# Places of results split in three, a block and a transfer in halves, the extra count read elsewhere

## The chip, the cores and the metric

The kernel runs on one core of one Trainium2 chip. The metric is the device time of one execution in microseconds. Lower is better.

## What is computed

One inference step of a one-layer decoder, for a prompt of 512 tokens and 8 decode tokens (520 rows of 1024 in all): projections, stick-breaking attention, sparse attention with compressed, selected and window branches, an output projection, and then the part this case is about, a mixture of 16 experts.

```python
x = x + W_out(mixers(rms_norm(x)))        # 520 rows, D_MODEL = 1024
h = rms_norm(x)
# top-1 of 4 groups, then top-2 of 4 experts in the group: every row has 2 experts
x = x + sum(weight[k] * expert[k](h) for k in 2)
# expert(h) = (silu(h @ w_gate) * (h @ w_up)) @ w_down;  w_gate, w_up: 1024 x 512; w_down: 512 x 1024; float32
y = rms_norm(x, norm_final)
```

## The kernel before

Every engine runs its own list of instructions, in an order written out by hand, and waits on semaphores. The engines are PE (matrix products), DVE, ACT, POOL (here: gathers and scatters by index) and SP (here: issues transfers).

The expert stage works through 16 units in a fixed order (`LAST` is unit 15, `LATE` is unit 14). Units 0 and 1 are the first and the last rows of two fixed experts and were prepared in advance; units 2 to 15 are one expert each. A unit has room for a fixed number of rows (`UNITS`: 128, 64, 128, 64, 96, 64, 128, 32, 96, 64, 128, 32, 96, 96, 64, 64). Rows of an expert that don't fit go to "extra" blocks of 128 rows, which a loop at the end works through (`overflow`, L2214): it reads their count from `extra_i` and skips the loop when the count is zero.

A unit `j` passes through these steps. PE turns the rows (`rows_of`), ACT and DVE copy them out of PSUM (`rows_out`, the DVE half on L2509), PE multiplies by w_gate and w_up (`gate_or_up`, L2772; a product of 64 rows or fewer is packed in column groups), ACT takes the exponential (L2405), DVE finishes the gate (`gated`, L2517 to L2519) and multiplies by up (`times_up`, L2525), PE turns the result (`transpose_acts`, L2778), ACT copies it (L2410), PE multiplies by w_down (L2801, for 128 rows L2762), ACT and DVE copy the result out (`y_out`, L2418 and L2608) and ACT stores it to `y_dram`. PE interleaves neighbouring units: gate(j), the turned activations of j-1, up(j), rows of j+1, down(j-1). For units 0 and 1, `two_blocks` (L2731) does gate and up.

Weights come in pieces of 2 MB (`CHUNKS`), three to an expert, into a ring of eight places. SP issues a piece as soon as PE is done with the piece that lay there before (L2294, L2245); the last pieces are, in this order, gate(15), down(14), up(15), down(15).

Between the units DVE has work that isn't any unit's own. After `rows_out(3)` in the turn of unit 2 it runs `extra_blocks` (L2622: how many rows of each expert fit, the list of extra blocks, their count) and `place_results` (L2533: the place of each row's two results in `y_dram`, `y_slots`, and a second table `more_slots`). Every instruction there waits for the one before (`link`).

At the end: POOL waits until the results of units up to 13 are stored and gathers them for five tiles of tokens, two gathers a tile (L2364). The results of units 14 and 15 stay in SBUF and are picked by products (L2934). Before up(15), PE runs products of 32 rows of zeros (`zero_banks`, L2718), which keep nothing. After the last `times_up`, DVE enters `overflow`, and then adds up the tiles: two operations a tile (L2693, L2697; the second writes PSUM and waits until PE has opened the banks with `open_banks`, L2718), PE adds the picked results, ACT sums the squares, DVE scales (L2703), SP stores.

Of the kernel before, what the change touches and what calls it, by code (L numbers as in the profile page):

```python
# [191 lines left out]
def body(nc, ctx, a, out, cf_at, cf_n, cb_at, cb_n):  # L192
    def sb(name, shape, dt=F32):
        return ctx.enter_context(nc.sbuf_tensor(name, shape, dt))
# [1940 lines left out]
    gathered = [view(reg1, 0, [4, D]), view(reg0, 4096, [4, D]), view(reg1, 8192, [2, D])]  # L2135
    gathered_more = view(reg1, 0, [2 * TILES, D])
    y_more = work[:, 1024:2048]
# [5 lines left out]
    row_f = sb("row_f", [P, 2 * TILES])  # L2143
    more_slots = sb("more_slots", [P, TILES, 2], U32)
    use("x", ("idx",), "dve")
# [18 lines left out]
    sg.mark("gain_in", "final", 16)  # L2164
    for n in ("picks", "picks_turned", "picked", "v_all", "v_gathered", "v_added"):
        sg.mark(n, 0)
# [46 lines left out]

    def overflow(eng, one, after=None, first=None):  # L2214

        sg.wait(eng, "extra", 0)
        count = eng.value_load(extra_i[0:1, 2 * EXTRA:2 * EXTRA + 1], min_val=0, max_val=EXTRA)
        with eng.If(count > 0):
            if first:
                first()  # L2220
            with eng.Fori(0, EXTRA) as v:
                with eng.If(v < count):
                    one(v)
            if after:
                after()
# [24 lines left out]
    def expert_sync(sp, kind, key):  # L2250
# [30 lines left out]
        elif kind == "experts":  # L2281
# [6 lines left out]
            for n in range(RING, len(CHUNKS)):  # L2288
                before, j = USED[n - RING]
                if CHUNKS[n] == ("gate", 3):  # L2290
                    sg.wait(sp, "x_dve", ("order",))
                if CHUNKS[n][0] == "gate":
                    next_expert(CHUNKS[n][1])
                sp.wait_ge(sg["e_" + before], freed(j))  # L2294
                load_chunk(sp, n, expert_reg[CHUNKS[n][1]])
                if CHUNKS[n] == ("gate", LATE - 1):
                    sg.wait(sp, "x_dve", ("idx",))
                    sg.wait(sp, "extra", 0)
                    sg.wait(sp, "y_slots", 0)
                    sp.dma_start(gain[:, :], a["norm_final"].rearrange("(o d) -> o d", o=1).partition_broadcast(P).rearrange(  # L2300
                        "p o d -> p (o d)")).then_inc(sg["gain_in"], 16)
            def more(v):
# [7 lines left out]
                sp.sem_inc(sg["v_passed_sp"], 1)  # L2310

            sp.wait_ge(sg["e_down"], finished(LAST))
            def rows_landed():
                for i in SUM_ORDER:
                    sg.wait(sp, f"gathered{i}", i)

            overflow(sp, more, lambda: sp.sem_inc(sg["v_all"], 1), rows_landed)
        elif kind == "final":
# [5 lines left out]
    def expert_gps(pool, kind, key):  # L2324
# [10 lines left out]
        elif kind == "experts":  # L2335
# [31 lines left out]

            def gather_more():
                pool.wait_ge(sg["v_all"], 2)
                for i in range(TILES):  # L2370
                    for k in range(2):
                        nc.gpsimd.indirect_dma_start(gathered_more[0:ROWS[i], 2 * i + k, :], None, y_dram,
                                                     bass.IndirectOffsetOnAxis(ap=more_slots[0:ROWS[i], i, k:k + 1], axis=0)
                                                     ).then_inc(sg["v_gathered"], 16)
                pool.wait_ge(sg["v_added"], 1)
                for i in SUM_ORDER:
                    for k in range(2):
                        nc.gpsimd.indirect_dma_start(gathered_rows(i, k), None, y_dram,
                                                     bass.IndirectOffsetOnAxis(ap=y_slots[0:ROWS[i], i, k:k + 1], axis=0)
                                                     ).then_inc(sg["v_gathered"], 16)  # L2380

            pool.wait_ge(sg["e_rowsT_full"], 2 * LAST)
            overflow(pool, more, gather_more)
    def expert_act(act, link, inverse_rms, kind, key):
# [10 lines left out]
        elif kind == "experts":  # L2395
# [55 lines left out]
            exp_gate(LAST)  # L2451
            y_out(LAST - 1)
            acts_out(LAST)
            y_out(LAST)

            def more(v):
# [7 lines left out]
                A.copy(y_more[:, 0:512], bank[2][:, :]).then_inc(sg["v_y"], 1)  # L2464
            overflow(act, more)
        elif kind == "final":
# [10 lines left out]
    def expert_dve(dve, link, kind, key):  # L2477
# [27 lines left out]
        elif kind == "experts":  # L2505
# [27 lines left out]
            def place_results():  # L2533
# [32 lines left out]
                link(V.tensor_scalar(late, late, float(LATE_ROW), None, ALU.add))  # L2566
                link(V.tensor_copy(y_slots[:, :, :].rearrange("p i k -> p (i k)"), late))
                link(V.tensor_scalar(to, row_f[:, :], float(EXPERT_ROWS - LATE_ROW), None, ALU.is_ge))
                link(V.tensor_tensor(to, to, row_f[:, :], ALU.mult))
                link(V.tensor_scalar(to, to, float(LATE_ROW), None, ALU.add))  # L2570
                V.tensor_copy(more_slots[:, :, :].rearrange("p i k -> p (i k)"), to).then_inc(sg["y_slots"], 1)

# [17 lines left out]

            def add_more():
                dve.wait_ge(sg["v_gathered"], 32 * TILES)
                for i in range(TILES):
                    r, xi = ROWS[i], x[0:ROWS[i], i, :]
                    for k in range(2):
                        link(V.scalar_tensor_tensor(xi, gathered_more[0:r, 2 * i + k, :], weight[0:r, i, k:k + 1], xi,
                                                    ALU.mult, ALU.add))
                V.memset(smi[:, 40:41], 0).then_inc(sg["v_added"], 1)
                dve.wait_ge(sg["v_gathered"], 64 * TILES)

# [20 lines left out]

            def extra_blocks():  # L2622
                le = extra[0:1, 64:64 + 16 * EXTRA].rearrange("p (v e) -> p v e", v=EXTRA)
                prod = extra[0:1, 64 + 16 * EXTRA:64 + 32 * EXTRA].rearrange("p (v e) -> p v e", v=EXTRA)
                ex, tl, rowf = (extra[0:1, 568 + EXTRA * q:568 + EXTRA * (q + 1)] for q in range(3))
# [6 lines left out]
                link(V.tensor_tensor_scan(cum, c["one"].to_broadcast([P, 16]), n, 0.0, ALU.mult, ALU.add))  # L2632

                link(V.tensor_tensor(le, cum[0:1].unsqueeze(1).to_broadcast([1, EXTRA, 16]),
                                     c["iota16"][0:1, 0:EXTRA].unsqueeze(2).to_broadcast([1, EXTRA, 16]), ALU.is_le))
# [24 lines left out]
            for j in range(2, NE):  # L2660
                gated(j)
                times_up(j)
                if j < LAST:
                    rows_out(j + 1)
                if j > 2:
                    y_out(j - 1)
                if j == 2:
                    extra_blocks()
                    place_results()
                if 5 <= j < 5 + TILES:  # L2670
                    picked_out(j - 5)
                if 4 <= j < 4 + TILES:
                    pick_rows(j - 4)
                if j == 4 + TILES:
                    V.memset(pick_more, 0.0)
            def more(v):
# [10 lines left out]
                V.tensor_copy(y_more[:, 512:D], bank[6][:, :]).then_inc(sg["v_y"], 1)  # L2687
            overflow(dve, more, add_more)
        elif kind == "final":
# [34 lines left out]

    def two_blocks(u, which, e):

        r0, n, _, _ = unit_blocks(u)[e]
        w, at_ = FF * n // P, FF * r0 // P
        for k in range(KD):
            for rows, h in column_groups(n):  # L2730
                ins = nc.tensor.matmul(hidden_to(u, which)[rows, at_:at_ + w], rowsT[u][:, k, r0:r0 + n],  # L2731
                                       chunk(("gate", "up")[which], e)[:, k, h * w:(h + 1) * w], start=(k == 0), stop=(k == KD - 1))
        return ins

    def expert_pe(pe, kind, key):
# [13 lines left out]
        elif kind == "experts":  # L2749
# [9 lines left out]
            def product(out_bank, lhs, rhs):  # L2759
                n = len(lhs)  # L2760
                for k in range(n):
                    ins = T.matmul(out_bank[:, :], lhs[k], rhs[k], start=(k == 0), stop=(k == n - 1))  # L2762
                return ins

            def gate_or_up(j, which, sem):
# [83 lines left out]
            sort_ids()  # L2849
            two_blocks(1, 1, 1).then_inc(sg["e_up"], 1)  # L2850
            pe.wait_ge(sg["e_act"], 1)
            transpose_acts(0, 4, sg["e_actT_full"])
            wait_chunk(pe, "down", 0)
            pe.wait_ge(sg["e_actT"], 1)
# [31 lines left out]
            pe.wait_ge(sg["picked"], TILES)  # L2886
            for _ in range(5):
                zero_banks(0, True, True)
            gate_or_up(LAST, 1, sg["e_up"])
            pe.wait_ge(sg["e_act"], NE)  # L2890
# [20 lines left out]
            def open_again():  # L2911
                for i in OPEN_FIRST:
                    ins = open_banks(i)
                ins.then_inc(sg["v_all"], 1)
                pe.wait_ge(sg["v_added"], 1)

# [3 lines left out]

            overflow(pe, more, open_again, close_banks)
        elif kind == "final":
# [380 lines left out]
```

## Time and profile before

| | |
|---|---|
| median of 3 runs | 748.8 us |
| lowest and highest of them | 748.26 and 754.77 us |
| the profiled execution's own time | 754.83 us |
| its span, first to last instruction | 753.0 us |
| its mean granted PE clock | 0.979 |

The rows further down come from the profiled execution, in us from the start of its span. It took 1.83 us more than its span.

### The profile page before, as it was taken

The numbers are of one execution on the slowest core, as the hardware profiler recorded it, in microseconds if no ns is written. First come the engines' busy times: TensorE is split into PE (matmuls) and PEld (weight loads), VectorE is DVE, ScalarE is ACT, GpSimd is POOL, SyncE is SP. The second block draws the span as 40 slices with busy tenths as digits, with TensorE's granted clock in tenths as the row PEclk, the third lists the DMA queues.
The fourth block names the chain that finished last, engine by engine and source line by source line (L and its number), as shares of the span: only waits on it lengthen the run. The fifth ranks groups of instructions, "written<-read, shape, count | busy, mean of one in ns | idle before, by whom it ended". The sixth has DMA issues, their size and how long they took to land.

```text
span 753.0 us, 13606 instructions
## 1 busy us (share of the span) xinstructions
PE 700.6 (93%) x5261; PEld 384.8 (51%) x5261; DVE 343.3 (46%) x770; ACT 216.2 (29%) x557; POOL 125.2 (17%) x174
## 2 busy tenths in 40 slices
PE   7969999999999979979989999989899999999975
PEld 3446456444554445545545654744464564566531
DVE  6422004594223465665775665614823442422228
ACT  1111101122311656657657831010111111101104
POOL 0111000120000533243253241111000100000050
PEclk9998999999999999999999999999999999999999
DMA  8265991676757530000000259999999999999994
GB/s 293 79 193 153 273 365 50 232 239 220 232 176 207 200 126 1 1 3 1 1 29 1 86 165 380 361 335 359 387 330 382 399 406 398 397 401 404 411 331 156
DMA packets 101524, 172.55 MB, mean 229 GB/s; under 512 B 22926, under 2 KB 40686, under 8 KB 101427
## 3 DMA queue, kind: packets, MB, share of 16 engines
q1 hardware_dynamic: 79714, 142.83, 53.3%
q10 hardware_dynamic: 18656, 20.35, 8.0%
q0 software_dynamic: 3088, 8.49, 3.3%
q8 instruction: 43, 0.70, 0.4%
q14 instruction: 23, 0.18, 0.1%
HBM read 151.78 MB, written 22.98 MB: 232 GB/s over the span
## 4 chain that ended last, share of the span: by engine, by line
PE 72%; DVE 7%; SPq 5%; ACT 4%; issue 4%; another core or an unknown queue 3%; DMA 3%; ACTq 0%; POOL 0%; DVEq 0%
PE bank L2772 15%; PE bank L3262 14%; PE bank L2009 7%; PE bank L2801 7%; PE bank L3245 6%; SPq L1192 4%; PE bank L1947 4%; PE bank L1926 3%; PE bank L1805 2%; PE bank L1960 2%; PE bank L2762 2%; DMA pages<-page_table 1%; PE bank L3266 1%; PE bank L2061 1%
## 5 line engine op out<-in xcount | busy, mean ns | idle before, releaser
L3262 PE MATMUL bank<-reg 128*128 128x512 f32 (+1 forms) x352 | 148.5, 568 | 0.8 <-DVE reg L3197 0.4
L2772 PE MATMUL bank<-reg,qreg 128*32 128x128 f32 (+2 forms) x1136 | 109.1, 346 | 1.4 <-DMA reg<-w_up 0.8
L3262 PEld LDWEIGHTS bank<-reg 128*128 128x128 f32 x352 | 65.4, 195 | 59.3 <-issue 55.6
L2772 PEld LDWEIGHTS bank<-reg,qreg 128*32 128x32 f32 (+2 forms) x1136 | 64.5, 128 | 43.6 <-issue 27.2
L1291 POOL TENSOR_SCALAR reg<-reg,st,gates 128x128 f32<-128x128 f32 (+3 forms) x64 | 41.4, 657 | 184.4 <-DVE st L1579 184.3
L3245 PE MATMUL bank<-cf,reg 128*128 128x128 f32 (+1 forms) x384 | 61.5, 279 | 9.8 <-DVE rt L1770 5.0
L2009 PE MATMUL bank<-reg 128*128 128x512 f32 x128 | 62.8, 613 | 0.4 <-DVE x L1691 0.3
L3245 PEld LDWEIGHTS bank<-cf,reg 128*128 128x128 f32 (+1 forms) x384 | 41.9, 142 | 29.7 <-issue 24.1
L3096 ACT ACTIVATE work<-bank 128x128 f32<-128x128 f32 (+5 forms) x107 | 40.8, 411 | 45.2 <-PE bank L3245 43.8
L3200 DVE COPY work<-bank 128x128 f32<-128x128 f32 (+4 forms) x55 | 22.8, 428 | 50.1 <-PE bank L3245 50.1
L1575 DVE TENSOR_REDUCE st<-bank 128x2 f32<-128x256 f32 (+3 forms) x32 | 26.3, 822 | 42.2 <-PE bank L1928 42.1
L2343 POOL DMA_INDIRECT work<-h_rows,ids x14 | 13.6, 970 | 182.9 <-PE bank L2820 128.0
L1406 ACT ACTIVATE reg<-bank,st 128x128 f32<-128x128 f32 (+3 forms) x64 | 33.2, 525 | 27.9 <-DVE st L1575 27.7
L1947 PE MATMUL bank<-work,vreg 128*64 128x128 f32 x480 | 37.7, 288 | 2.3 <-DVE work L3200 2.3
L2517 DVE TENSOR_SCALAR work<-work 128x256 f32<-128x256 f32 (+3 forms) x16 | 5.4, 335 | 74.8 <-ACT work L2405 74.8
L3063 POOL TENSOR_TENSOR reg<-reg,cf 128x128 f32<-128x128 f32 (+5 forms) x30 | 15.4, 533 | 144.5 <-ACT reg L3153 136.5
L1947 PEld LDWEIGHTS bank<-work,vreg 128*64 128x64 f32 x480 | 25.9, 139 | 24.5 <-issue 21.7
L2518 DVE RECIPROCAL work<-work 128x256 f32<-128x256 f32 (+3 forms) x16 | 36.0, 2253 | 0.6
L2801 PE MATMUL bank<-reg,work 128*32 128x256 f32 (+1 forms) x256 | 33.1, 478 | 2.9 <-ACT work L2410 2.9
L2009 PEld LDWEIGHTS bank<-reg 128*128 128x128 f32 x128 | 22.2, 194 | 17.0 <-issue 16.1
L2418 ACT COPY work<-bank 128x512 f32<-128x512 f32 (+1 forms) x16 | 9.0, 560 | 72.1 <-PE bank L2801 51.8
L3153 ACT COPY reg<-bank 128x512 f32<-128x512 f32 (+1 forms) x20 | 11.0, 548 | 63.9 <-PE bank L3262 63.9
(379 smaller groups left out, 944.9 us busy)
## 6 DMA issues: line engine op xcount, KB each, us to landing
reg<-w_up SPq DMA_DIRECT2D x13, 2048.0 KB, 15.0
reg<-w_gate SPq DMA_DIRECT2D x12, 2048.0 KB, 14.4
reg<-w_down SPq DMA_DIRECT2D x9, 2048.0 KB, 17.6
reg<-w_in ACTq DMA_DIRECT2D x16, 512.0 KB, 5.8
vreg<-w_down SPq DMA_DIRECT2D x4, 2048.0 KB
expert_rows<-vreg SPq DMA_DIRECT2D x14, 512.0 KB, 6.4
reg<-cache_sb_k SPq DMA_DIRECT2D x16, 256.0 KB, 4.2
reg<-cache_sb_v SPq DMA_DIRECT2D x16, 256.0 KB, 4.3
```

The costliest lines, as they stand in the source:

```text
L1192: sp.dma_start(dst[64 * pg:64 * pg + 64, l], src[:, l]).then_inc(sg[f"pair{q % PAIRS}"], 16)
L1291: ins = G.tensor_scalar(prob, prob, w[:, e:e + 1], gate[:, e:e + 1], ALU.mult, ALU.mult)
L1406: nc.scalar.activation(prob_of(key, e)[:, 0:n], at(ring, key)[:, 0:n], ACT.Exp, bias=st[:, top:top + 1], accum_out=st[:, col:col + 1]).the ...
L1575: V.tensor_reduce(st[:, top:top + 2], psum[:, 2:4, 0:n], AX.X, ALU.max, negate=True).then_inc(sg["arg"], 1)
L1947: ins = T.matmul(to[64 * e:64 * e + 64, :], v, probT[:, turn_at[key] % 3, e, k * P:(k + 1) * P], start=(k == 0 and b != WIN), stop=(k == i ...
L2009: ins = T.matmul(at(ring, ("wout", i, group))[0:r, :], chunks_of(i)[:, part, 0:r], w_out[group // 2][:, k, 512 * half:512 * half + 512], s ...
L2518: link_loop(V.reciprocal(s_, s_), 3 * j + 2)
L2772: ins = T.matmul(to[rows, at_:at_ + w], rowsT[b][:, k, r0:r0 + n], w_[:, k, h * w:(h + 1) * w], start=(k == 0), stop=(k == KD - 1))
L2801: ins = T.matmul(to[rows, at_:at_ + w], actsT[j % 2][:, 4 * r0 // P + k % per, a0:a0 + n], w_[:, k, w * h:w * h + w], start=(k == 0), stop ...
L3096: ins = nc.scalar.activation(dst, src, ACT.Copy, scale=scale)
L3245: ins = nc.tensor.transpose(dst, src, ident[0:src.shape[0], 0:src.shape[0]])
L3262: ins = nc.tensor.matmul(at("m", ("proj", n))[:, 0:w], hT[:, k, i * P:(i + 1) * P], win[:, pos % 2, k, 0:w], start=(k == 0), stop=(k == KD ...
```

## The change

- DVE: `extra_blocks` is cut in two. Its first nine lines become `sizes_by_rank` and stay in the turn of unit 2. The rest runs in the turn of unit 3, after `rows_out(4)`; `place_results` runs after that, behind `y_out(2)`. The table `more_slots`, its four instructions, and the second gather and addition for extra blocks are gone.
- PE, unit 1: the second block's up product runs its first four of eight steps, then the turned activations of unit 0, then the other four steps.
- The piece up(15) comes in two transfers of 1 MB with a semaphore each; PE starts on the first half.
- Six pairs of zero products stand before up(15), where there were five.
- The count of extra blocks is read into a register earlier: on DVE ahead of the last `times_up`, on ACT ahead of the last `acts_out`, on PE ahead of up(15), on SP ahead of the wait for the last down product. On POOL the place is the same.

```diff
+    def extra_count(eng):
+        sg.wait(eng, "extra", 0)
+        return eng.value_load(extra_i[0:1, 2 * EXTRA:2 * EXTRA + 1], min_val=0, max_val=EXTRA)
-    def overflow(eng, one, after=None, first=None):
-        sg.wait(eng, "extra", 0)
-        count = eng.value_load(extra_i[0:1, 2 * EXTRA:2 * EXTRA + 1], min_val=0, max_val=EXTRA)
+    def overflow(eng, count, one, after=None, first=None):
         with eng.If(count > 0):
...
+                if CHUNKS[n] == ("up", LAST):
+                    src = a["w_up"][0, bass.ds(expert_reg[LAST], 1)].rearrange("o (k p) f -> p (o k) f", p=P)
+                    sp.dma_start(chunk("up", LAST)[:, 0:KD // 2, :], src[:, 0:KD // 2, :]).then_inc(sg["half_up"], 16)
+                    sp.dma_start(chunk("up", LAST)[:, KD // 2:KD, :], src[:, KD // 2:KD, :]
+                                 ).then_inc(sg[f"slot{HOME['up', LAST]}"], 16)
...
-                V.tensor_copy(more_slots[:, :, :].rearrange("p i k -> p (i k)"), to).then_inc(sg["y_slots"], 1)
+                V.tensor_copy(y_slots[:, :, :].rearrange("p i k -> p (i k)"), late).then_inc(sg["y_slots"], 1)
...
             for j in range(2, NE):
                 gated(j)
+                if j == LAST:
+                    count = extra_count(dve)
                 times_up(j)
                 if j < LAST:
                     rows_out(j + 1)
+                if j == 2:
+                    sizes_by_rank()
+                if j == 3:
+                    extra_blocks()
                 if j > 2:
                     y_out(j - 1)
-                if j == 2:
-                    extra_blocks()
+                if j == 3:
                     place_results()
...
+            def last_up():
+                to = hidden_to(LAST, 1)
+                (r0, n, e, _), = unit_blocks(LAST)
+                w, w_ = FF * n // P, chunk("up", e)
+                pe.wait_ge(sg["half_up"], 16)
+                for k in range(KD):
+                    if k == KD // 2:
+                        wait_chunk(pe, "up", e)
+                    for rows, h in column_groups(n):
+                        ins = T.matmul(to[rows, 0:w], rowsT[LAST % 2][:, k, 0:n], w_[:, k, h * w:(h + 1) * w],
+                                       start=(k == 0), stop=(k == KD - 1))
+                ins.then_inc(sg["e_up"], 1)
...
-            two_blocks(1, 1, 1).then_inc(sg["e_up"], 1)
+            two_blocks(1, 1, 1, range(0, KD // 2))
             pe.wait_ge(sg["e_act"], 1)
             transpose_acts(0, 4, sg["e_actT_full"])
+            two_blocks(1, 1, 1, range(KD // 2, KD)).then_inc(sg["e_up"], 1)
...
-            for _ in range(5):
+            for _ in range(6):
                 zero_banks(0, True, True)
-            gate_or_up(LAST, 1, sg["e_up"])
+            count = extra_count(pe)
+            last_up()
```

## Rows read from the trace of the kernel before

**Rows 1.** The page: span, and its part 1.

```profile
span 753.0 us, 13606 instructions
PE 700.6 (93%) x5261; PEld 384.8 (51%) x5261; DVE 343.3 (46%) x770; ACT 216.2 (29%) x557; POOL 125.2 (17%) x174
```

**Rows 2.** Stretches: us; busy (count) by engine; granted clock; DMA share, GB/s.

```profile
495.00:507.00 12.00, 10.99 (x66) 3.97 (x66) 0.00 (x0) 0.78 (x2) 0.00 (x0) 0.86 0.92 299
550.60:568.00 17.40, 17.40 (x193) 10.54 (x189) 7.70 (x11) 2.58 (x6) 0.97 (x1) 1.00 0.93 318
568.00:595.00 27.00, 27.00 (x180) 12.48 (x180) 10.81 (x22) 2.89 (x6) 1.90 (x2) 1.00 1.04 398
680.00:709.60 29.60, 29.60 (x361) 16.82 (x358) 8.17 (x11) 3.02 (x7) 0.00 (x0) 1.00 1.04 407
...
543.45:546.86 3.41, 3.38 (x16) 2.17 (x18) 0.53 (x1) 0.00 (x0) 0.00 (x0) 0.50 1.05 408
```

**Rows 3.** Tile w_gate at 689.3: gate(15)'s transfer, issue and landing.

```profile
L2245 SPq DMA_DIRECT2D reg<-w_gate x1: 1714/1714/1714, 689.3 to 689.3; - x1
DMA to landing us min/median/max: 18.6/18.6/18.6
```

**Rows 4.** Timeline, PE, unit 4: start, us, instruction, [idle before <- releaser].

```profile
543.48 7.21 PE L2772 MATMUL bank<-qreg 128*64 128x256 f32 x96 [2.61 <-DVE qreg L2509]
550.99 5.56 PE L2772 MATMUL bank<-reg,qreg 128*64 128x256 f32 x96
```

**Rows 5.** Timeline, DVE, units 2 and 3.

```profile
525.12 0.42 DVE L2617 TENSOR_TENSOR gain<-gain,cf 128x256 f32<-128x256 f32 x1
528.38 0.36 DVE L2634 TENSOR_TENSOR gain<-gain,cf 1x208 f32<-1x208 f32 x1
532.43 0.15 DVE L2546 SCALAR_TENSOR_TENSOR gain<-expert,slot_f 128x10 f32<-128x10 f32 x1
539.84 0.17 DVE L2571 CAST more_slots<-gain 128x10 uint32<-128x10 f32 x1
542.83 0.55 DVE L2509 COPY qreg<-bank 128x384 f32<-128x384 f32 x1
```

**Rows 6.** Timeline, all engines, from 490.

```profile
490.53 1.96 PE L2731 MATMUL bank<-qreg 128*32 128x128 f32 x64
492.01 1.07 POOL L2343 DMA_INDIRECT work<-h_rows,ids  x1 [10.37 <-DVE ids L2612]
492.42 0.65 PE L2778 MATMUL bank<-cf,work 128*128 128x128 f32 x4
494.82 0.59 ACT L2410 COPY work<-bank 128x512 f32<-128x512 f32 x1 [12.86 <-remote]
495.55 5.35 PE L2801 MATMUL bank<-reg,work 128*64 128x512 f32 x16 [2.48 <-ACT work L2410]
503.60 3.65 PE L2801 MATMUL bank<-vreg,work 128*64 128x512 f32 x16
```

**Rows 7.** Timeline, PE, from 709.

```profile
709.86 3.67 PE L2772 MATMUL bank<-reg,qreg 128*64 128x256 f32 x32
717.48 2.33 PE L2718 MATMUL bank<-cb,wr 32*128 32x512 bf16 x10
720.63 5.36 PE L2772 MATMUL bank<-reg,qreg 128*64 128x256 f32 x32 [0.83 <-DMA reg<-w_up]
```

**Rows 8.** Timeline, DVE, from 728.

```profile
728.04 0.42 DVE L2525 TENSOR_TENSOR work<-work,bank 128x256 f32<-128x256 f32 x1 [11.35 <-remote]
729.60 1.28 DVE L2693 SCALAR_TENSOR_TENSOR x<-reg,weight,x 128x1024 f32<-128x1024 f32 x1 [1.14 <-issue]
732.28 1.29 DVE L2697 SCALAR_TENSOR_TENSOR bank<-reg,weight,x 128x1024 f32<-128x1024 f32 x1 [1.40 <-remote]
748.60 1.28 DVE L2703 SCALAR_TENSOR_TENSOR x<-bank,small,gain 128x1024 f32<-128x1024 f32 x1 [0.24 <-ACT small L2474]
```

**Rows 9.** Timeline, POOL, the last of ten gathers.

```profile
730.71 0.98 POOL L2364 DMA_INDIRECT reg<-expert_rows,y_slots  x1 [0.30 <-issue]
```

More of the change, by code:

```diff
@@ L2135, in body @@
     gathered = [view(reg1, 0, [4, D]), view(reg0, 4096, [4, D]), view(reg1, 8192, [2, D])]
-    gathered_more = view(reg1, 0, [2 * TILES, D])
     y_more = work[:, 1024:2048]
@@ L2143, in body @@
     row_f = sb("row_f", [P, 2 * TILES])
-    more_slots = sb("more_slots", [P, TILES, 2], U32)
     use("x", ("idx",), "dve")
@@ L2164, in body @@
     sg.mark("gain_in", "final", 16)
-    for n in ("picks", "picks_turned", "picked", "v_all", "v_gathered", "v_added"):
+    for n in ("picks", "picks_turned", "picked", "v_all", "v_gathered", "half_up"):
         sg.mark(n, 0)
@@ L2294, in expert_sync @@
                 sp.wait_ge(sg["e_" + before], freed(j))
-                load_chunk(sp, n, expert_reg[CHUNKS[n][1]])
+                if CHUNKS[n] == ("up", LAST):
[3 more added lines that the diff above has]
+                                 ).then_inc(sg[f"slot{HOME['up', LAST]}"], 16)
+                else:
+                    load_chunk(sp, n, expert_reg[CHUNKS[n][1]])
                 if CHUNKS[n] == ("gate", LATE - 1):
@@ L2310, in more @@
                 sp.sem_inc(sg["v_passed_sp"], 1)
+            count = extra_count(sp)
             sp.wait_ge(sg["e_down"], finished(LAST))
@@ L2315, in rows_landed @@
                     sg.wait(sp, f"gathered{i}", i)
-            overflow(sp, more, lambda: sp.sem_inc(sg["v_all"], 1), rows_landed)
+            overflow(sp, count, more, lambda: sp.sem_inc(sg["v_all"], 1), rows_landed)
         elif kind == "final":
@@ L2366, in expert_gps, with gather_again @@
                                                  ).then_inc(sg[f"gathered{i}"], 16)
-            def gather_more():
+            def gather_again():
                 pool.wait_ge(sg["v_all"], 2)
[L2370 to L2375, printed above, removed]
                 for i in SUM_ORDER:
@@ L2382, in expert_gps @@
             pool.wait_ge(sg["e_rowsT_full"], 2 * LAST)
-            overflow(pool, more, gather_more)
+            overflow(pool, extra_count(pool), more, gather_again)
     def expert_act(act, link, inverse_rms, kind, key):
@@ L2452, in expert_act @@
             y_out(LAST - 1)
+            count = extra_count(act)
             acts_out(LAST)
@@ L2464, in more @@
                 A.copy(y_more[:, 0:512], bank[2][:, :]).then_inc(sg["v_y"], 1)
-            overflow(act, more)
+            overflow(act, count, more)
         elif kind == "final":
@@ L2566, in place_results @@
                 link(V.tensor_scalar(late, late, float(LATE_ROW), None, ALU.add))
[L2567 to L2570, printed above, removed]
-                V.tensor_copy(more_slots[:, :, :].rearrange("p i k -> p (i k)"), to).then_inc(sg["y_slots"], 1)
+                V.tensor_copy(y_slots[:, :, :].rearrange("p i k -> p (i k)"), late).then_inc(sg["y_slots"], 1)
             def pick_rows(i):
@@ L2589, in picked_out, with gathered_again @@
                 ins.then_inc(sg["picked"], 1)
-            def add_more():
+            def gathered_again():
                 dve.wait_ge(sg["v_gathered"], 32 * TILES)
[L2593 to L2599, printed above, removed]
             def y_out(j):
@@ L2620, in by_rank, with sizes_by_rank @@
                 link(V.tensor_reduce(to, eq, AX.X, ALU.add))
[L2622 to L2625, printed above, removed]
+            def sizes_by_rank():
                 by_rank(size, c["size16"])
@@ L2632, in extra_blocks @@
                 link(V.tensor_tensor_scan(cum, c["one"].to_broadcast([P, 16]), n, 0.0, ALU.mult, ALU.add))
+            def extra_blocks():
+                le = extra[0:1, 64:64 + 16 * EXTRA].rearrange("p (v e) -> p v e", v=EXTRA)
+                prod = extra[0:1, 64 + 16 * EXTRA:64 + 32 * EXTRA].rearrange("p (v e) -> p v e", v=EXTRA)
+                ex, tl, rowf = (extra[0:1, 568 + EXTRA * q:568 + EXTRA * (q + 1)] for q in range(3))
                 link(V.tensor_tensor(le, cum[0:1].unsqueeze(1).to_broadcast([1, EXTRA, 16]),
@@ L2687, in more @@
                 V.tensor_copy(y_more[:, 512:D], bank[6][:, :]).then_inc(sg["v_y"], 1)
-            overflow(dve, more, add_more)
+            overflow(dve, count, more, gathered_again)
         elif kind == "final":
@@ L2723, in open_banks, with two_blocks @@
         return zero_banks(i, True, False)
-    def two_blocks(u, which, e):
+    def two_blocks(u, which, e, ks=range(KD)):
         r0, n, _, _ = unit_blocks(u)[e]
         w, at_ = FF * n // P, FF * r0 // P
-        for k in range(KD):
+        for k in ks:
             for rows, h in column_groups(n):
@@ L2914, in open_again @@
                 ins.then_inc(sg["v_all"], 1)
-                pe.wait_ge(sg["v_added"], 1)
             def close_banks():
@@ L2919, in close_banks @@
                     zero_banks(i, False, True)
-            overflow(pe, more, open_again, close_banks)
+            overflow(pe, count, more, open_again, close_banks)
         elif kind == "final":
```

## The prediction

> **What bounds the kernel now.** I read the page first: PE is busy for 93% of the span [rows 1], so an idle PE is what to look for, and in the expert stage there are few gaps. Then the windows view, stretch by stretch: from 550 on PE is busy for all of each stretch, and the transfers run at about 400 GB/s from 568 on, but only at 299 and 318 GB/s in two stretches ahead of that [rows 2]. So two things run nearly level: PE, and the stream of weights. The timelines show where PE gives time away. At unit 4 it waits 2.61 us for DVE's copy on L2509 and then takes 7.21 us for the gate block, where the up block of the same unit, with as many products, takes 5.56 us [rows 4]; in that stretch the granted clock is 0.50, the 1.2 GHz level, and the engine stood idle just before [rows 2]. At 493 it waits 2.48 us for ACT's copy, and the 64-row down block behind that takes 5.35 us, where the next one takes 3.65 us [rows 6]. At the end it waits 0.83 us for the piece up(15) [rows 7]. From 732.28 the chain is DVE's: fourteen operations of about 1.28 us to 749.9, nearly without a gap [rows 8].
>
> The profiled execution took 754.83 us, 6.0 us over the median of 748.8 and level with the slowest of the three runs. The sum is made in the profiled execution and its difference is taken off the median; that the runs scatter by 6 us is a reason to keep the range wide. About 1% (7.5 us) is what a measurement of this kernel can tell from no change.
>
> **Part 1, places of results in three.** Between L2509 at 525.12 and L2509 at 542.83 DVE ran the sizes (528.38 - 525.12 = 3.26 us), the extra blocks (532.43 - 528.38 = 4.05 us), the places (to 540.01, 7.58 us) and then gate and up of unit 3 [rows 5]. PE stood at unit 4 until that last copy. Afterwards only the sizes stand ahead of the copy, so it runs some 7 us earlier, before PE is through with down(2), and PE's 2.61 us are gone. With the wait goes the slow spell: 7.21 - 5.56 = 1.65 us. Together 4.26 us; the bounds are 2.61 (the clock falls all the same) and 4.26, and I take 4.26, since all other blocks that follow at once run at the higher level. The moved work costs nothing on PE: extra blocks (4.05 us) run beside down(2), and the places, less four instructions of 0.2 us, 6.8 us, beside gate(4) and up(4), which take 5.6 us each. What is late next is gate and multiplication of unit 4 on DVE, behind the places: 2.8 us for unit 3 (from 540.01 to 542.83 [rows 5]), by the width some 3.5 to 4 us for unit 4. They end near the end of up(4), and PE needs them only after down(3) and gate(5). If that cover went, PE would wait there for the difference.
>
> **Part 2, unit 1's up block in halves.** PE ran the whole block (1.96 us), then the turned activations (0.65 us) [rows 6]. Now half of the block, 0.98 us, goes behind them: ACT can start up to 1 us earlier, and PE has 1 us of its own work while ACT copies (0.59 us). But ACT's start at 494.82 was not at PE's recorded end, 493.07: the signal came 1.75 us late, while POOL issued two gathers (from 492.01), and the profile gives its origin as remote [rows 6]. If the signal is on time, down of unit 0 starts at 493.1 in place of 495.55 and the slow spell (5.35 - 3.65 = 1.70 us) goes too: 4.1 us. If it is as late as now, ACT's copy ends only at 494.7: 0.8 us. Between the two, with the late signal but no slow spell: 2.5 us, which I take; PE is then idle for 1.6 us, less than in any of the waits that a slow spell followed but the last [rows 4, 6, 7].
>
> So PE leads by 4.26 + 2.5 = 6.8 us (bounds 3.4 and 8.4).
>
> **Can the weights follow?** gate(15) was issued at 689.3 and landed 18.6 us later, at 707.9; PE took it at 709.86 [rows 3, 7]. The slack there is 1.9 us, and at up(15) it is nothing. A lead over 1.9 us reaches the end only if the stream comes earlier too. It can where it was not full: at 318 in place of 398 GB/s, 17.4 us lose 3.5 us; at 299, 12 us lose 3.0 us [rows 2]. SP issues a piece when PE frees its place, so the lead fills these gaps: all of 3.5 us, as the lead there is larger, and half of 3.0 us, since the lead there is only part 2's. Bounds 0 and 6.5 us, value 5.0 us. With 1.9 us of slack that lets 6.9 us through: PE's 6.8 us just pass.
>
> The Trainium skill (DMA: Bandwidth & Descriptors, section Where 436 GB/s comes from) gives about 358 GB/s as what a core gets from HBM, and says that this side binds. By that there would be little to recover: 318 is near it, and the sum would be that of the second case below. The rows show 398 and 407 GB/s over 27 and 30 us [rows 2], so here the measurement decides against it.
>
> **Part 3, last up in two transfers, six pairs.** PE's zero products cost one pair more, 2.33 / 5 = 0.47 us [rows 7]; they lie ahead of the piece, on PE's own path only if PE is later than the stream. They end at 719.81 + 0.47 - 6.8 = 713.5. The first half of the piece (1 MB, 2.6 us at 400 GB/s) lands at 713.0, the second at 720.6 - 5.0 = 715.6. The first four steps take 1.85 us (half of 3.67 [rows 7]) and end at 715.4, the others end at 717.5, or at 719.2 if a slow spell falls there as it did before. Recorded before: 726.0. So up(15) ends 6.8 to 8.5 us earlier. One more issue on SP (some 0.4 us) waits behind a full queue anyway.
>
> **Part 4, the count.** Behind the last `times_up` DVE stood 1.14 us before L2693 [rows 8]; the load of the count is most of it. Now it runs while DVE waits for up(15). But 1.40 us of waiting followed at L2697, so that at most 0.9 us comes out, and only if PE's signal for the opened banks comes sooner; I take 0. On PE, ACT and SP the read lies beside waits or queued products: 0.
>
> **The end.** DVE's L2525 began 2.05 us after PE's recorded end of up(15), and L2697 at 732.28, 0.6 us after POOL's last gather (731.69) [rows 8, 9]; both waits are marked remote, and both lie in POOL's ten gathers. I keep that lateness. The gathers start when unit 13 is stored, so they move with PE's lead, 6.8 us; up(15) moves by no less. The fourteen operations from L2697 on stay as they are. Sum: -6.8 us, 754.83 to 748.0; off the median, 742.0 us. With the bounds: a lead of 3.4 gives 745.4, a lead of 8.4 gives 740.4.
>
> **The rivals.**
> - The weights don't come earlier: the stream was at its limit all the time, and the low stretches are small packets. Then PE's lead shrinks to the slack, 1.9 us, and the split piece adds up to 1 us: 1.5 to 3 us of gain, 746.5. For it: landing slack falls to nothing by the end [rows 3, 7]. Against it: the two low stretches [rows 2].
> - It doesn't do what it says: PE's signals stay late beside POOL's gathers and slow spells turn up elsewhere, or the unprofiled runs, 6 us shorter, don't have these waits. 748.5.
> - Slower: PE waits for every one of the last pieces, and the clock stays at the lower level from up(15) through the last down block and the final products. A slow spell costs 1.65 to 1.70 us [rows 4, 6]; three are 5.1 us, less 1.5 us: 752.4. It decides if the stream gains under 2 us and PE idles more than it works between pieces. Against it: a 64-row piece takes PE 3.67 us [rows 7] of the 5.3 us that 2 MB take at 400 GB/s.
>
> **How the numbers follow.** Forecast 0.64, weights 0.20, no effect 0.10, slower 0.06. Predicted 742.0. The range takes the forecast's bounds, the second case and part of the third: 739.8 to 748.6. Faster by over 1% means under 741.3: two in five of the forecast's cases, and a little for a longer lead, 0.28. Slower by over 1% needs a fifth spell and more: 0.04. Within 1%: 0.68.
>
> **What would show it.** In the profile after: no wait on L2509 at unit 4 and gate(4) near 5.5 us; the first down block at about 3.65 us and starting by 494.8; the stretch to 568 near 400 GB/s; L2772's last group at about 718 in two parts; L2697 near 725.5, and DVE's chain unchanged behind it. The prediction is wrong if PE's waits for w_up or w_gate turn up from unit 13 on and grow to several us, or if POOL's gathers start no earlier than 715.

## The result, and the profile after

The changed kernel takes 746.31 us (median of 21 runs, 741.98 to 749.84), the kernel before on the same chip 749.42 us (21 runs, 745.91 to 754.77). The ratio is 0.9957, 95% interval 0.9941 to 0.9973: 3.1 us less, where 6.8 us less was forecast. The time lies in the range and on the right side; less than half of the forecast gain is there.

The profiled execution of the kernel after took 748.01 us, 1.7 us over its median. That of before took 754.83 us, level with the slowest of its 21 runs, 5.4 us over its median. So the two profiled executions do differ by 6.8 us, and that agreement is worth nothing: most of it is in the one of before.

The page of the kernel after:

```profile
span 746.2 us, 13609 instructions
...
PE 700.9 (94%) x5263; PEld 384.5 (52%) x5263; DVE 342.6 (46%) x766; ACT 216.3 (29%) x557; POOL 125.1 (17%) x174
```

PE, timeline of the kernel after (start, us, instruction, idle time before it and what ended it). L2812 is the down block, L2783 gate and up, L2716 the zero products, L2772 the new up(15):

```profile
494.82 3.65 PE L2812 MATMUL bank<-reg,work 128*64 128x512 f32 x16
538.37 5.56 PE L2783 MATMUL bank<-qreg 128*64 128x256 f32 x96
...
544.23 5.56 PE L2783 MATMUL bank<-reg,qreg 128*64 128x256 f32 x96
...
698.55 5.52 PE L2812 MATMUL bank<-qreg,work 128*64 128x512 f32 x48 [1.18 <-DMA qreg<-w_down]
...
708.51 3.65 PE L2812 MATMUL bank<-vreg,work 128*64 128x512 f32 x16 [0.47 <-DMA vreg<-w_down]
712.09 2.76 PE L2716 MATMUL bank<-cb,wr 32*128 32x512 bf16 x12
714.78 3.67 PE L2772 MATMUL bank<-reg,qreg 128*64 128x256 f32 x32
...
721.91 6.61 PE L2812 MATMUL bank<-reg,work 128*64 128x512 f32 x16 [1.44 <-DMA reg<-w_down]
```

The first three rows answer to [rows 4, 6]: the wait for DVE and both slow blocks (those at the 1.2 GHz level) are gone (5.56 us for gate(4), 3.65 us for the first down block). In the rest the releaser is a transfer: PE now waits for down(13), down(14) and down(15), where before it waited once, for up(15) [rows 7].

DVE and POOL, timelines of the kernel after. L2512 is the copy at which PE stood, L2570 the last of the places, L2528 `times_up`, L2691 the first addition, L2695 the second of a tile, L2372 the gathers (first and last of ten):

```profile
531.59 0.56 DVE L2512 COPY qreg<-bank 128x384 f32<-128x384 f32 x1 [0.31 <-PE bank L2831]
...
545.69 0.17 DVE L2570 CAST y_slots<-gain 128x10 uint32<-128x10 f32 x1
...
718.50 0.42 DVE L2528 TENSOR_TENSOR work<-work,bank 128x256 f32<-128x256 f32 x1 [7.30 <-PE bank L2772]
723.04 1.28 DVE L2691 SCALAR_TENSOR_TENSOR x<-reg,weight,x 128x1024 f32<-128x1024 f32 x1 [4.12 <-DMA reg<-expert_rows,y_slots]
...
729.90 1.29 DVE L2695 SCALAR_TENSOR_TENSOR bank<-reg,weight,x 128x1024 f32<-128x1024 f32 x1 [0.57 <-PE bank L2716]
...
741.80 1.28 DVE L2701 SCALAR_TENSOR_TENSOR x<-bank,small,gain 128x1024 f32<-128x1024 f32 x1 [0.43 <-ACT small L2477]
```

```profile
714.16 0.96 POOL L2372 DMA_INDIRECT reg<-expert_rows,y_slots  x1 [42.80 <-issue]
...
725.44 1.01 POOL L2372 DMA_INDIRECT reg<-expert_rows,y_slots  x1 [0.30 <-issue]
```

L2512 now runs 6.8 us before gate(4), and the places lie beside gate(4) and up(4). At the end the releasers marked remote [rows 8] are gone; the first addition waits for the landing of the first gather. `times_up` follows PE's end of up(15) (718.45) by 0.05 us, where it was 2.05 us before.

Stretches of the kernel after (us; busy and count by engine; granted clock; DMA share, GB/s):

```profile
495.00:507.00 12.00, 11.54 (x98) 4.73 (x100) 1.76 (x3) 1.54 (x3) 1.31 (x2) 1.00 1.01 349
...
544.23:602.34 58.11, 58.11 (x493) 30.92 (x492) 24.75 (x54) 7.17 (x16) 3.89 (x4) 1.00 1.04 397
...
682.34:708.40 26.06, 24.52 (x237) 12.81 (x227) 5.13 (x9) 3.10 (x8) 0.00 (x0) 1.00 1.04 411
...
721.07:727.90 6.83, 5.99 (x14) 1.92 (x16) 4.79 (x4) 0.00 (x0) 4.16 (x5) 0.50 0.91 314
```

The stream of weights is even from up(4) on, at 397 to 411 GB/s; the hole of 318 GB/s [rows 2] is closed. PE is the engine with idle time now (24.52 of 26.06 us). In the last row PE is at the 1.2 GHz level behind its wait for down(15), and the last down block takes 6.61 us in place of 3.65 us.

### The profile page after: what moved, and what is told of

Its sections match the earlier page's. It is cut to its first block, busy times and chain, and to the rows that moved or that the text cites. A ratio compares the mean times of both kernels' runs of the same rounds, so it can differ in the third digit from the quotient of the medians.

```text
span 746.2 us, 13609 instructions
## 1 busy us (share of the span) xinstructions
PE 700.9 (94%) x5263; PEld 384.5 (52%) x5263; DVE 342.6 (46%) x766; ACT 216.3 (29%) x557; POOL 125.1 (17%) x174
## 4 chain that ended last, share of the span: by engine, by line
PE 75%; SPq 8%; DMA 5%; ACT 4%; DVE 4%; issue 3%; POOL 0%; DVEq 0%; ACTq 0%
PE bank L2783 15%; PE bank L3274 13%; PE bank L2009 7%; PE bank L2812 6%; PE bank L3257 6%; SPq L1192 5%; PE bank L1947 3%; PE bank L1926 3%; DMA reg<-w_down 3%; PE bank L2760 3%; PE bank L1805 2%; PE bank L1960 2%; PE bank L2729 2%; DMA pages<-page_table 1%; PE bank L2946 1%
## 5 line engine op out<-in xcount | busy, mean ns | idle before, releaser
L2783 PE MATMUL bank<-reg,qreg 128*32 128x128 f32 (+2 forms) x1104 | 103.8, 341 | 0.6 <-ACT qreg L2401 0.6
L2783 PEld LDWEIGHTS bank<-reg,qreg 128*32 128x32 f32 (+2 forms) x1104 | 61.5, 126 | 40.4 <-issue 25.7
L2009 PE MATMUL bank<-reg 128*128 128x512 f32 x128 | 64.8, 631 | 0.4 <-DVE x L1691 0.3
L2812 PE MATMUL bank<-reg,work 128*32 128x256 f32 (+1 forms) x256 | 34.3, 488 | 1.9 <-DMA reg<-w_down 1.4
L2420 ACT COPY work<-bank 128x512 f32<-128x512 f32 (+1 forms) x16 | 9.0, 560 | 77.9 <-PE bank L2812 57.6
```

The lines of the kernel that those rows point to most:

```text
L2009: ins = T.matmul(at(ring, ("wout", i, group))[0:r, :], chunks_of(i)[:, part, 0:r], w_out[group // 2][:, k, 512 * half:512 * half + 512], s ...
L2783: ins = T.matmul(to[rows, at_:at_ + w], rowsT[b][:, k, r0:r0 + n], w_[:, k, h * w:(h + 1) * w], start=(k == 0), stop=(k == KD - 1))
L2812: ins = T.matmul(to[rows, at_:at_ + w], actsT[j % 2][:, 4 * r0 // P + k % per, a0:a0 + n], w_[:, k, w * h:w * h + w], start=(k == 0), stop ...
```

## The experiments

Every kernel was timed in five rounds against the kernel before on the same chip, in three groups: e1 to e4, e5 to e8, e9 and e10. To compare profiles I count from the first product of the expert stage (units 0 and 1, at 473.69 in the profile of before), since what lies ahead of it scatters by up to 3 us (473.31 to 476.36). In us from there: the start of up(4), which tells PE's lead; POOL's first gather; the end of DVE's last operation.

| kernel | up(4) | first gather | end | ratio to before, 95% interval |
|---|---|---|---|---|
| before, the profile of the prediction | 77.30 | 245.84 | 276.19 | |
| e1, before again | 73.55 | 242.28 | 269.90 | 1.0000 [0.9987, 1.0013] |
| e2, part 1 alone | 69.19 | 238.92 | 267.25 | 0.9969 [0.9951, 0.9987] |
| e3, part 2 alone | 72.85 | 241.53 | 268.95 | 0.9995 [0.9980, 1.0010] |
| e4, part 3's transfers alone | 73.56 | 242.06 | 269.99 | 1.0007 [0.9986, 1.0027] |
| after | 68.50 | 238.43 | 267.36 | 0.9957 [0.9941, 0.9973] |
| e5, after again | 68.50 | 238.59 | 267.08 | 0.9976 [0.9956, 0.9996] |
| e6, after, part 1's order undone | 70.36 | 239.26 | 268.30 | 0.9996 [0.9977, 1.0015] |
| e7, after, down(15) in two | 68.50 | 237.94 | 266.41 | 0.9969 [0.9951, 0.9987] |
| e8, after, no zero products | 68.49 | 239.27 | 269.62 | 0.9973 [0.9954, 0.9992] |
| e9, after, half of down(12) | 68.56 | 238.18 | 265.45 | 0.9927 [0.9905, 0.9949] |
| e10, before, half of down(12) | 73.56 | 242.22 | 269.80 | 0.9999 [0.9982, 1.0015] |

**e1, the kernel before once more** (no edit).

> The kernel before, unchanged, to get a second profile of it. Theory A (one execution's accidents): the late signals of PE beside POOL's gathers (1.75 us at 493, 2.05 us at the last multiplication, some 2.7 us at the first opened banks) belong to the execution that was profiled and not to the kernel, so here they are absent or elsewhere, the multiplication follows PE's end by about 0.1 us, and the execution is 3 to 6 us shorter than 754.8. Theory B (the kernel's own): they stand at the same places with the same sizes, and the execution takes 754 us or so. By both the ratio to the kernel before is 1.000 within its interval.

Measured: 749.06 us against 749.31; span of the profile 748.0 us, 5.0 us less than in the first profile of the same kernel. PE, then ACT and DVE, in this profile (L2801 down, L2772 gate and up, L2410 and L2525 the copy and `times_up`, L2693 the first addition):

```profile
494.78 3.65 PE L2801 MATMUL bank<-reg,work 128*64 128x512 f32 x16 [0.77 <-ACT work L2410]
...
541.00 7.25 PE L2772 MATMUL bank<-qreg 128*64 128x256 f32 x96 [2.60 <-DVE qreg L2509]
...
718.30 5.36 PE L2772 MATMUL bank<-reg,qreg 128*64 128x256 f32 x32 [0.93 <-DMA reg<-w_up]
```

```profile
494.05 0.59 ACT L2410 COPY work<-bank 128x512 f32<-128x512 f32 x1 [10.98 <-PE bank L2778]
...
723.77 0.42 DVE L2525 TENSOR_TENSOR work<-work,bank 128x256 f32<-128x256 f32 x1 [9.52 <-PE bank L2772]
725.96 1.28 DVE L2693 SCALAR_TENSOR_TENSOR x<-reg,weight,x 128x1024 f32<-128x1024 f32 x1 [1.77 <-DMA reg<-expert_rows,y_slots]
```

The stall and the slow block at unit 4 are there again, to 0.04 us. The late signals are not: ACT starts 0.03 us after PE's end (493.36 + 0.66 = 494.02) and not 1.75 us after it [rows 6], the first down block takes 3.65 us and not 5.35, and DVE follows up(15) by 0.11 us, not 2.05. The 3.77 us between the stage's start and gate(2) (36.38 against 32.61 us) and 2.7 us between POOL's first gather and the end (30.35 against 27.62 us) belonged to that one execution. None of the eleven other profiles (after, and e1 to e10) has such a late signal of PE. Why that execution had them stays open.

**e2, part 1 alone**, on the kernel before:

```diff
-            def extra_blocks():
...
+            def sizes_by_rank():
...
+            def extra_blocks():
...
+                if j == 2:
+                    sizes_by_rank()
+                if j == 3:
+                    extra_blocks()
                 if j > 2:
                     y_out(j - 1)
-                if j == 2:
-                    extra_blocks()
+                if j == 3:
                     place_results()
```

> Only the places in three parts, all else as before (the second table of places is still made, four instructions more on DVE). Theory A: this is the part that carries the gain; the wait of 2.6 us at unit 4 and its slow spell are gone, and of the 4.3 us that this gives PE the stream of weights lets 2 to 3 us through to the end: -0.3 to -0.4%. Rival (the stream is full): PE's lead is waited away at the last pieces, under -0.1%.

Measured: 747.02 us, ratio 0.9969, 2.3 us less (1.0 to 3.7). PE at gate(4):

```profile
539.66 5.56 PE L2776 MATMUL bank<-qreg 128*64 128x256 f32 x96
```

No wait and no slow block: up(4) starts 4.36 us sooner than in e1 (73.55 to 69.19), against the forecast term of 4.26. Of this, 3.36 us are left at the first gather and 2.65 us at the end.

**e3, part 2 alone**:

```diff
-    def two_blocks(u, which, e):
+    def two_blocks(u, which, e, ks=range(KD)):
...
-        for k in range(KD):
+        for k in ks:
...
-            two_blocks(1, 1, 1).then_inc(sg["e_up"], 1)
+            two_blocks(1, 1, 1, range(0, KD // 2))
             pe.wait_ge(sg["e_act"], 1)
             transpose_acts(0, 4, sg["e_actT_full"])
+            two_blocks(1, 1, 1, range(KD // 2, KD)).then_inc(sg["e_up"], 1)
```

> Only unit 1's up block in halves around the turned activations. Theory A: without a late signal the wait ahead of the first down block shrinks from some 0.9 us to nothing; with the slow spell mostly absent either way the gain is 0 to 1 us, under 0.15%. Rival (as predicted): 2.5 us of lead, of which 1.9 us of slack and the stream let 2 us through: -0.25%.

Measured: 748.96 us, ratio 0.9995, no difference that can be told. In the timeline of PE and ACT around the second half:

```profile
492.91 1.08 PE L2731 MATMUL bank<-qreg 128*32 128x128 f32 x32
493.01 0.59 ACT L2410 COPY work<-bank 128x512 f32<-128x512 f32 x1 [10.11 <-PE bank L2778]
...
493.92 3.65 PE L2801 MATMUL bank<-reg,work 128*64 128x512 f32 x16
```

The half block covers ACT's copy, as it should; the wait that it covers is 0.77 us (e1), not 2.48 us, and the lead is 73.55 - 72.85 = 0.70 us. The forecast term was 2.5 us.

**e4, part 3's transfers alone**:

```diff
-                load_chunk(sp, n, expert_reg[CHUNKS[n][1]])
+                if CHUNKS[n] == ("up", LAST):
+                    src = a["w_up"][0, bass.ds(expert_reg[LAST], 1)].rearrange("o (k p) f -> p (o k) f", p=P)
+                    sp.dma_start(chunk("up", LAST)[:, 0:KD // 2, :], src[:, 0:KD // 2, :]).then_inc(sg["w_first"], 16)
+                    sp.dma_start(chunk("up", LAST)[:, KD // 2:KD, :], src[:, KD // 2:KD, :]
+                                 ).then_inc(sg[f"slot{HOME['up', LAST]}"], 16)
+                else:
+                    load_chunk(sp, n, expert_reg[CHUNKS[n][1]])
...
+            def last_up():
...
-            gate_or_up(LAST, 1, sg["e_up"])
+            last_up()
```

> Only the last up piece in two transfers, products begun on the first half. Theory A: up(15) ends up to 1.8 us earlier, but the last down piece and the gathers land no earlier, so 0 to 1.5 us, -0.1 to -0.2%. Rival: the gathers of tile 0 (8.5 us from their issue to their landing) set the end already, and the gain is nothing.

Measured: 749.92 us, ratio 1.0007. PE at up(15) and at the last down block:

```profile
717.09 3.67 PE L2780 MATMUL bank<-reg,qreg 128*64 128x256 f32 x32
...
724.84 5.35 PE L2820 MATMUL bank<-reg,work 128*64 128x512 f32 x16 [1.99 <-DMA reg<-w_down]
```

The block of up(15) runs without a wait at the higher level, as forecast. But the next piece comes no sooner: the wait and the slow block move one piece on, to down(15). Nothing is gained.

**e5, the kernel after once more** (no edit).

> The changed kernel, unchanged, for a second profile and a second ratio. Theory A: again no late signal, ratio about 0.996 to the kernel before, and at the end the first addition waits for the gather of tile 0 and the last down block for its weights, as in the first profile of it. If the wait for the last down piece (1.44 us, then 6.6 us for a 3.65 us block) was an accident of that profile, it is shorter here.

Measured: 747.03 us against 748.86, ratio 0.9976. The two measurements of the change overlap (0.9941 to 0.9973 and 0.9956 to 0.9996): 1.8 to 3.1 us. In the profile PE waits 1.15 us for down(13) and 2.42 us for down(15).

**e6, the kernel after with the order of part 1 undone** (the table `more_slots` stays out):

```diff
+                if j > 2:
+                    y_out(j - 1)
                 if j == 2:
                     sizes_by_rank()
-                if j == 3:
                     extra_blocks()
-                if j > 2:
-                    y_out(j - 1)
-                if j == 3:
                     place_results()
```

> The changed kernel with sizes, extra blocks and places all in unit 2 again, all else as changed. Theory A (part 1 alone carries the gain): 0.999 to 1.000 of the kernel before, with the wait of 2.6 us at unit 4 and its slow spell back. Rival (the other parts add 1 us or more): 0.997 to 0.9985.

Measured: 748.37 us, ratio 0.9996: without the order of part 1 there is no gain to measure. At gate(4):

```profile
539.02 5.56 PE L2781 MATMUL bank<-qreg 128*64 128x256 f32 x96 [1.78 <-DVE qreg L2512]
```

The wait is back, 0.82 us shorter than in e1, about the four instructions of `more_slots`, and this time no slow block follows it. Its profile still ends 1.6 us ahead of e1's, while its ratio gives 0.3 us (-1.1 to 1.7): they agree only at the edge of the interval.

**e7, the kernel after with down(15) in two transfers**, the block begun on the first:

```diff
+                elif CHUNKS[n] == ("down", LAST):
+                    src = a["w_down"][0, bass.ds(expert_reg[LAST], 1)].rearrange("o (k p) f -> p (o k) f", p=P)
+                    sp.dma_start(chunk("down", LAST)[:, 0:2, :], src[:, 0:2, :]).then_inc(sg["w_first"], 16)
+                    sp.dma_start(chunk("down", LAST)[:, 2:4, :], src[:, 2:4, :]
+                                 ).then_inc(sg[f"slot{HOME['down', LAST]}"], 16)
...
+                    if half and k == 2:
+                        half()
...
-            finish_down(LAST)
...
+            pe.wait_ge(sg["w_first"], 32)
+            down_block(LAST, 0, half=lambda: wait_chunk(pe, "down", LAST)).then_inc(sg["e_down"], 1)
```

> The changed kernel with the last down piece in two transfers of 1 MB as well, the last down block begun on the first. If that piece's landing is what now ends last, the block starts up to 1.5 us earlier and the end comes 0.5 to 1.5 us earlier: 0.9940 to 0.9950 of the kernel before. Rival (the gather of tile 0 sets the end, 14 operations of DVE behind it): no change against the changed kernel, 0.9957.

Measured: 746.50 us, ratio 0.9969, against 0.9976 for the kernel after on the same chip: not to be told apart. PE at down(13) and at the two halves of the last block:

```profile
695.74 5.52 PE L2819 MATMUL bank<-qreg,work 128*64 128x512 f32 x48 [0.80 <-DMA qreg<-w_down]
...
717.76 1.94 PE L2819 MATMUL bank<-reg,work 128*64 128x512 f32 x8
720.61 1.94 PE L2819 MATMUL bank<-reg,work 128*64 128x512 f32 x8 [0.91 <-DMA reg<-w_down]
```

The block is done at 722.55 - 473.31 = 249.24 us of the stage, against 252.79 us in the profile after (728.52 - 475.73). The end moves by 0.7 to 0.95 us, as DVE's chain behind the gathers sets it; of this, 0.5 to 0.65 us stand already at the first gather (237.94 against 238.43 and 238.59), which the edit doesn't touch.

**e8, the kernel after without the six pairs of zero products**:

```diff
-            for _ in range(6):
+            for _ in range(0):
                 zero_banks(0, True, True)
```

> The changed kernel without the six pairs of zero products ahead of up(15). If they only fill PE's wait for the first half of the piece: PE waits there instead, a slow spell may follow, up(15) ends within 2 us of where it did, and since the first addition waits 4 us for the gather of tile 0 anyway, the time is the same within 0.1%. Rival (they keep the clock up through the end): 1 to 2 us slower, 0.997 to 0.998 of the kernel before.

Measured: 747.79 us, ratio 0.9973, equal to the kernel after. PE at the second half of up(15) and at the last down block:

```profile
717.38 1.95 PE L2772 MATMUL bank<-reg,qreg 128*64 128x256 f32 x16 [2.09 <-DMA reg<-w_up]
...
724.68 6.49 PE L2812 MATMUL bank<-reg,work 128*64 128x512 f32 x16 [3.34 <-DMA reg<-w_down]
```

PE now waits 2.09 us where it spent 2.76 us on zeros; the pairs lie in a wait for weights and cost nothing. The profile ends later than those of the kernel after (269.62 us), but it is of the slowest of the twelve runs, 750.67 us, and is 0.7 to 0.8 us behind already at the first gather.

**e9 and e10, half of the piece down(12) left out**, on the kernel after and on the kernel before:

```diff
+                elif CHUNKS[n] == ("down", 12):
+                    src = a["w_down"][0, bass.ds(expert_reg[12], 1)].rearrange("o (k p) f -> p (o k) f", p=P)
+                    sp.dma_start(chunk("down", 12)[:, 0:2, :], src[:, 0:2, :]).then_inc(sg[f"slot{HOME['down', 12]}"], 16)
```

> The changed kernel, but the piece down(12) is transferred only by half (1 MB in place of 2 MB); PE multiplies the other half with what the place held before, so unit 12's results are wrong and their time is not. 1 MB is about 2.6 us at the 398 GB/s of the middle stretch. Theory 1 (part of the lead from parts 1 and 2 is waited away for the weights): PE's wait of 1.15 to 1.18 us for down(13) in the two profiles of the changed kernel goes to 0, the stretch from up(4) to POOL's first gather falls from 170.0 to about 168.7 us, as long as it is in the kernel before; the wait of 1.4 to 2.4 us for down(15) goes too or shrinks below 0.5 us. The ratio to the kernel before is 0.993 to 0.996. Theory 2 (the lead is lost on the way of unit 13's stores and POOL's gathers, whatever the weights do): the wait for down(13) goes, but the first gather follows up(4) by 169.9 us or more all the same, and the ratio stays at that of the changed kernel, 0.9957 to 0.9976.

> The kernel before, but the piece down(12) is transferred only by half (1 MB in place of 2 MB); PE multiplies the other half with what the place held before. Theory 1 (before, PE sets the pace up to gate(15), and only up(15) behind it waits for weights): no wait ahead of up(15) changes, the stretch from up(4) to POOL's first gather stays at 168.6 us within 0.3, and only the 0.9 us wait for up(15) goes; the ratio is 0.998 to 1.001. Theory 2 (the weights set the pace of the whole last third in the kernel before as well): the first gather comes over 1 us earlier after up(4), and the ratio is 0.996 or lower.

Measured: e9 744.44 us, ratio 0.9927 [0.9905, 0.9949]; e10 749.59 us, ratio 0.9999 [0.9982, 1.0015]. The same 1 MB less is worth nothing in the kernel before and brings the kernel after from 0.9957 and 0.9976 to 0.9927 (its interval still touches that of the first of the two, between 0.9941 and 0.9949). PE in e9 at up(13), down(13) and down(15):

```profile
676.02 5.56 PE L2786 MATMUL bank<-reg,qreg 128*64 128x256 f32 x96 [0.91 <-DMA reg<-w_up]
...
695.92 5.52 PE L2815 MATMUL bank<-qreg,work 128*64 128x512 f32 x48
...
718.27 3.65 PE L2815 MATMUL bank<-reg,work 128*64 128x512 f32 x16 [0.53 <-DMA reg<-w_down]
```

PE in e10 at the same down(13), at up(15) and at down(15):

```profile
702.06 5.52 PE L2805 MATMUL bank<-qreg,work 128*64 128x512 f32 x48
...
717.77 3.67 PE L2776 MATMUL bank<-reg,qreg 128*64 128x256 f32 x32
...
723.46 3.65 PE L2805 MATMUL bank<-reg,work 128*64 128x512 f32 x16
```

In e9 the wait for down(13) is gone and that for down(15) is 0.53 us at the higher level. One number of the expectation missed: the first gather follows up(4) by 169.62 us, not 168.7, because in this profile PE waited 0.91 us for up(13), a piece issued ahead of the shortened one. So the wait had turned up further ahead rather than vanished; the gain came from the pieces behind. In e10 the wait for up(15) goes (for down(15) there was none in e1), the first gather follows up(4) by 168.66 us, as in e1 (168.73), and the end moves by 0.1 us. The first addition comes 1.6 us sooner than in e1 (724.78 - 475.44 = 249.34 against 725.96 - 474.99 = 250.97 us), but the chain of work that ended last runs through POOL's gathers and waits for a later one; no piece of weights is on it.

## Why the prediction was right in its direction and wrong in its size

**Part 1 (4.26 us): right.** The wait and the slow block went together, 4.36 us of lead in e2, and e6, where the order is undone, loses the gain. What e2 gains, 0.9969, can't be told from the whole change (0.9957 and 0.9976). The work that was moved costs PE nothing (544.23, up(4), without a wait, and busy for all of the 58.11 us from there).

**Part 2 (2.5 us): wrong, mis-sized.** The step "with the late signal but no slow spell: 2.5 us, which I take" measured 0.70 us. I took a signal that came 1.75 us late, and the 5.35 us block behind it, for what the kernel does. e1 shows neither. PE's real lead is 73.55 - 68.50 = 5.05 us, not 6.8.

**"With 1.9 us of slack that lets 6.9 us through: PE's 6.8 us just pass": wrong.** The pieces came sooner, but by half of the 5.0 us. The landing of down(13) shows it; the first two lines are of the kernel after, the others of e1 (issue and its length in ns, then us to landing):

```profile
L2246 SPq DMA_DIRECT2D qreg<-w_down x1: 4867/4867/4867, 679.1 to 679.1; - x1
...
DMA to landing us min/median/max: 19.4/19.4/19.4
```

```profile
L2245 SPq DMA_DIRECT2D qreg<-w_down x1: 4891/4891/4891, 681.3 to 681.3; - x1
...
DMA to landing us min/median/max: 18.9/18.9/18.9
```

679.1 + 19.4 - 475.7 = 222.8 us after the stage's start, against 681.3 + 18.9 - 475.0 = 225.2 in e1: 2.4 us sooner by these rounded rows. PE began down(13) in e1 at 701.61, 1.4 us after the landing. So 2.4 + 1.4 = 3.8 us of the 5.05 could pass, and PE waits for the rest: 1.18 us at 698.55. The slack that counted was the 1.4 us of down(13), not the 1.9 us of gate(15), a later piece. Half of 3.0 us was to come out of the 299 GB/s at 495 to 507 [rows 2]; e1 moved 359 GB/s there and the kernel after 349, so there was nothing to fill. That hole too belonged to the one execution. The other one, taken at 3.5 us, is the kernel's own: in the 17.4 us from 0.39 us ahead of up(4) on, e1 shows 319 GB/s again and the kernel after 401. Of these 3.5 us, 2.4 arrive at down(13); why not all stays open.

**The end ("I keep that lateness", "so they move with PE's lead", "The fourteen operations from L2697 on stay as they are"): wrong.** The gathers come 3.7 to 3.85 us sooner, the end 2.5 to 2.8 us (table, after and e5 against e1). So 0.9 to 1.3 us are lost behind the first gather. There PE waits 1.44 to 2.42 us for down(15), with a last down block at the lower level (6.61 and 5.35 us), and the first addition follows the first gather by 8.88 and 9.23 us, in e1 by 8.69. The sum had no term for down(15), and it is this piece that now sets the end. The chain of work that ended last, in the kernel after (start, us, what; L2420 is ACT's copy of the last down product, L2716 opens banks, L2946 adds the picked results):

```profile
700.03 21.75 DMA reg<-w_down
...
721.91 6.63 PE bank L2812 x16
...
728.55 0.59 ACT work L2420
...
729.20 1.03 PE bank L2716 x4
730.23 5.65 PE bank L2946 x24
```

The same chain in e1 comes from the second gather:

```profile
718.54 7.40 DMA reg<-expert_rows,y_slots
...
725.96 1.30 DVE x L2693
```

In e5 it comes from down(15) again; in e7, where the block starts on half of the piece, from the gathers. e9 is the test of the weights as a whole: with the stream 1 MB shorter, the lead of 5 us reaches the end nearly whole, 269.90 - 265.45 = 4.45 us in the profile and 5.5 us by the medians (3.8 to 7.1). That the weights take what is missing is shown; how much of it each of the late waits costs by itself is not.

**Parts 3 and 4 (nothing on the sum): right.** up(15) runs in 3.67 us without a wait, `times_up` and the gathers come as the rows above show, and neither e4 nor e8 moves the time. The count, on its own, was not tried.

So the sum reads: 4.36 and 0.70, together 5.05 us of lead in place of 6.8, less 2.2 to 2.5 us that the weights take back; 2.5 to 2.8 us in the profiles, 1.8 and 3.1 us by the two medians. The result lies at the time of the first rival (746.5 us), but not by its mechanism: before, the stream was not at its limit all the time (319 GB/s at up(4) in e1), and PE's lead brought it there. The Trainium skill (DMA: Bandwidth & Descriptors, Where 436 GB/s comes from) puts what a core gets from HBM at about 358 GB/s. The trace differs: the stretches after show 397 to 411 GB/s over 58 and 26 us. That the stream has a limit which binds does hold here, but the measured figure is the higher one.

## What to carry to other kernels

Before terms are read from a profile, set its own time beside the runs: where it is the slowest of them, look for waits whose origin is remote or whose signal comes well after the recorded end, and price the edit without them; a second profile of the unchanged kernel shows whether they come again. Where an engine and a stream of transfers run level, an engine's lead is worth the slack at the first piece that comes late plus what the stream itself gains, so look up that piece's landing first, and the last piece's, which may come to set the end. To find out which of the two binds, shorten one transfer in both kernels: what gains nothing before and much after is the new bound.

## What the runs showed of the hardware

- In one of twelve profiles signals of PE came 1.59 to 2.80 us after the recorded end of the product, at two places (492 to 495 and 726 to 733), both while POOL issued gathers or just behind them. The same gathers stand there in the other eleven, where ACT's copy and DVE's `times_up` follow PE's end within 0.14 us. What sets it off stays open.
- A wait of PE isn't always followed by a slow block: behind 2.60 us the gate block took 7.25 us at a mean granted clock of 0.76 (e1), behind 1.78 us 5.56 us at 1.00 at the same place (e6); behind 1.18 us down(13) stayed at the higher level, behind 1.44 us the last down block took 6.61 us at a granted clock of 0.50 (after).
